# One decoder step on eight cores: per-engine orders as turns, power copies on ScalarE, LayerNorm in place, decay subtraction as a bias

**Profile.** How to read it: one execution, slowest core, us unless ns; L and a number is a source line. 1 busy time by engine, 2 the same in 40 slices (tenths; PEclk the granted TensorE clock), 3 DMA queues, 4 the chain that set the end, 5 groups by cost and what they waited for, 6 DMA issues and landing times.

```text
span 3162.8 us, 51571 instructions; the slowest of 8 cores (3126.9 to 3162.8 us)
## 1 busy us (share of the span) xinstructions
PE 2422.1 (77%) x15866; PEld 1362.6 (43%) x15866; DVE 1889.4 (60%) x2989; ACT 1428.8 (45%) x2310; POOL 1208.3 (38%) x1530
## 2 busy tenths in 40 slices
PE   0677667987985798769965889669957996796697
PEld 0344446843542444335533445335423443444344
DVE  1587775347568767665578647665587653425633
ACT  1455564336545655454355544455365642212211
POOL 1234432134354525552345224453455344213213
PEclk9788886688996899889986999889977998796697
DMA  8355646554870576436631466447722665686495
GB/s 163 64 92 98 118 88 160 143 101 68 126 115 11 95 128 122 98 63 117 107 65 29 86 116 117 87 77 128 118 45 53 117 125 144 136 161 151 110 173 117
DMA packets 124631, 334.75 MB, mean 106 GB/s; under 512 B 14896, under 2 KB 16688, under 8 KB 124208
## 3 DMA queue, kind: packets, MB, share of 16 engines
q0 software_dynamic: 69840, 232.88, 44.9%
q1 hardware_dynamic: 54528, 98.59, 11.1%
HBM read 537.08 MB, written 28.62 MB: 179 GB/s over the span
## 4 chain that ended last, share of the span: by engine, by line
PE 53%; DVE 18%; issue 12%; ACT 8%; DMA 4%; POOL 4%; DVEq 1%; ACTq 0%; SPq 0%; POOLq 0%
PE ps L937 17%; PE ps L958 8%; PE ps L782 7%; PE ps L848 3%; DMA XR<-x_p 3%; DVE H L1330 3%; PE ps L906 3%; DVE F L1336 3%; DVE T L1330 3%; DVE big L1330 2%; PE ps L1029 2%; PE ps L1056 2%; PE ps L840 2%; POOL Pt L1723 2%; PE ps L799 1%
## 5 line engine op out<-in xcount | busy, mean ns | idle before, releaser
L937 PE MATMUL ps<-uf,ws 128*128 128x512 bf16 x2816 | 662.1, 386 | 26.6 <-ACT uf L1222 9.4
L782 PE MATMUL ps<-u,ws 128*128 128x512 bf16 x1536 | 424.4, 428 | 48.6 <-DVE y L1336 12.9
L937 PEld LDWEIGHTS ps<-uf,ws 128*128 128x128 bf16 x2816 | 271.9, 99 | 338.4 <-issue 56.1
L1336 DVE SCALAR_TENSOR_TENSOR F<-F,convw 128x512 f32<-128x512 f32 x384 | 378.8, 986 | 28.2 <-DVE F L1333 0.5
L1169 ACT ACTIVATE H<-ps 128x512 bf16<-128x512 f32 x384 | 227.6, 593 | 317.9 <-PE ps L840 252.1
L1330 DVE TENSOR_TENSOR big<-T,ps 128x512 bf16<-128x512 f32 x176 | 120.9, 687 | 327.9 <-PE ps L937 297.3
L958 PE MATMUL ps<-big,ws 128*128 128x512 bf16 x1408 | 313.8, 379 | 3.6 <-DVE big L1330 3.5
L840 PE MATMUL ps<-H 128*128 128x128 bf16 x1280 | 140.0, 240 | 196.2 <-DVE H L1444 90.1
L1330 DVE TENSOR_TENSOR H<-H,ps 128x512 bf16<-128x512 bf16 x384 | 260.1, 677 | 39.3 <-PE ps L850 24.3
L1444 DVE CAST H<-ps 128x512 bf16<-128x512 f32 x256 | 175.7, 686 | 171.0 <-PE ps L848 169.7
L782 PEld LDWEIGHTS ps<-u,ws 128*128 128x128 bf16 x1536 | 159.5, 108 | 250.0 <-issue 133.3
(11 more groups left out here) (254 smaller groups left out, 4486.7 us busy)
## 6 DMA issues: line engine op xcount, KB each, us to landing
ws<-w_upp POOLq DMA_DIRECT2D x176, 512.0 KB, 7.7
ws<-w_inp POOLq DMA_DIRECT2D x96, 512.0 KB, 7.4
ws<-w_dnp POOLq DMA_DIRECT2D x128, 352.0 KB, 5.8
ws<-ada_wp POOLq DMA_DIRECT2D x48, 512.0 KB, 7.0
XR<-x_p SPq DMA_DIRECT2D x64, 256.0 KB, 6.1
Pt<-crow_d SPq DMA_DIRECT2D x64, 256.0 KB, 5.2
big<-S_in SPq DMA_DIRECT2D x64, 256.0 KB, 4.0
ws<-w_outp POOLq DMA_DIRECT2D x32, 512.0 KB, 6.5
```

The costliest lines, as they stand in the source:

```text
L782: ins = pe.matmul(pt, wt[:, k, hh_(step % 2)], u_t[:, k, :], start=(k == 0), stop=(k == KC - 1))
L937: ins = pe.matmul(pt, wt[:, k, hh_(0 if kind == "ug" else 1)], uf[:, k, :], start=(k == 0), stop=(k == KC - 1))
L1336: return v.scalar_tensor_tensor(out=out, in0=in0, scalar=scalar, in1=in1, op0=op0, op1=op1)
```

**Timings so far.**

| what | value |
|---|---|
| time, median of 3 | 3160.68 us (3155.4 to 3170.49) |
| profiled execution: its time, and its span | 3165.03 us, 3162.8 us |
| spans of the cores | 3126.9 to 3162.8 us |
| TensorE (PE) busy | 2422.1 us, 77% |
| VectorE (DVE) busy | 1889.4 us, 60% |
| ScalarE (ACT) busy | 1428.8 us, 45% |
| GpSimd (POOL) busy | 1208.3 us, 38% |
| chain that ended last | PE 53%, DVE 18%, issue 12%, ACT 8%, DMA 4%, POOL 4% |

**Reference program.**

```python
# every sub-layer f, with shift, scale and gate from the condition c
u = y * (1 + scale) + shift
y = layer_norm(DN_ALPHA * y + gate * f(u), ln_g, ln_b)

# gated delta rule, per chunk (CHUNK = 64 in the reference, 128 in the kernel)
g = cumsum(g)
decay = exp(where(tri, g[:, None] - g[None, :], -inf))
A = where(strict, (kb @ k.T) * decay, 0)
sol = triangular_solve(A + I, [v * beta, kb * exp(g)])      # solved in the kernel by powers of A
attn_local = where(tri, (q @ k.T) * decay, 0)
v_new = val - kc @ S
o = qd @ S + al @ v_new
S = S * gl + kd.T @ v_new

# causal conv on q, k, v
y = silu(sum(ext[:, j:j + L] * w[j] for j in range(4)))

# pool mixer, windows 2, 4, 8, 16
pooled = window_sum / count - u
```

**Patch.**

- The positions and offsets are gone. Each engine's order is a string with one letter for a step, and the steps of each kind are taken in their sequence.
- The powers `p2` to `p5` get a matmul of 128 columns of their own, ahead of the sum's, and are copied out of PSUM by ScalarE. Before, one matmul of 256 columns made `p` and the summand together, and VectorE copied `p`.
- LayerNorm works in `y` itself; `mean*rstd` lies in a PSUM bank. The next sub-layer's input is computed straight from the normalised value, with gain and shift folded into its scale and bias, ahead of the write of `y`.
- The subtraction of the decay column is the bias of ScalarE's exponential, which becomes four instructions of 128 columns.
- Smaller: the pool mixer's division is fused into its subtraction, the convolution starts with its last tap, and the mask of the next sample is made one sample ahead.

```diff
 PD_STEPS = ["tr", "pK", "trA", "q1", "p1"]
 for _l in range(1, 5):
-    PD_STEPS += [f"q{_l + 1}", f"t{_l}"]
+    PD_STEPS += [f"q{_l + 1}", f"p{_l + 1}", f"t{_l}"]
 PD_STEPS += ["q6", "t5", "t6"]
 RC_STEPS = ["w", "vn", "o", "ds", "ss"]
-LEV_STEPS = ["p1"]
-for _l in range(1, 5):
-    LEV_STEPS += [f"p{_l + 1}", f"t{_l}"]
+P_ON_ACT = (2, 3, 4, 5)
+TAP_ON_ACT = ()
+LEV_STEPS = []
+for _l in range(5):
+    LEV_STEPS += ([] if _l + 1 in P_ON_ACT else [f"p{_l + 1}"]) + ([f"t{_l}"] if _l else [])
 LEV_STEPS += ["t5", "t6"]
-PREP = ("PX", "PY", "P0", "P1", "P2", "L0", "L1", "L2", "L3", "L4", "L5", "L6")
+PREP = ("PX", "P0", "P1", "P2", "L0", "L1", "L2", "L3", "L4", "L5", "L6")
...
-WIN = 100
-
-CHAIN = {'P0': -1, 'P1': 8, 'P2': 17, 'L0': 28, 'L1': 37, 'L2': 44, 'L3': 54, 'L4': 72, 'L5': 83, 'L6': 96, 'R1': 33, 
...
-LAG = {('cum', 'ACT'): 4, ('P1', 'SP'): 20, ('P1', 'DVE'): -5, ('dn', 'ACT'): 15, ('ug', 'ACT'): 2, ('R3', 'DVE'): 5, 
...
+LETTER = {"L0": "D", "L1": "E", "L2": "F", "L3": "G", "L4": "H", "L5": "I", "L6": "J", "P0": "A", "P1": "B", "P2": "C", "PX": "P", "R1": "K", "R2":
...
+TURNS = {
+    "PE": (
+        "mmmmmmmmVVVVVVapppppepppppppmfVmVmppmpfmVpAmCpDKEFpGHVmIVJApLmCMVDNpEFKGmpHmpIpJAmLpCMfDNEFKmmGVHmImJAVLpCMfDpmENpFVKmGpHmIVJALCMDNppEKmFVGp",
...
+    "DVE": (
+        "mmmmmmmmRaccccccccccccccccemhmmccmccmhcBAcDcEmcFcGcHcImcJABmMcDcEOFcGcmHmIJABmMDEOFhmmGHmImJABcMcDhEmcOFcGmcHcIcJABmMcDOEmcFcGcHcmcIcJABcDMm",
...
+def sequences():
+
+    every = {}
+
+    def steps(kind, *ranges):
+        every[kind] = [(kind, *i) for i in itertools.product(*ranges)]
+    for kind in PREP + ("R1", "R2", "R3", "R4", "R5"):
...
-    steps = sorted(placed(), key=lambda x: x[0])
-    at = {}
-    for e in ENGINES:
-        at[e] = [(pos + LAG.get((step[0], e), 0), step) for pos, step in steps]
...
+    kinds = {letter: kind for kind, letter in LETTER.items()}
+    order = {}
+    for engine, turns in TURNS.items():
+        rest = {kind: iter(steps) for kind, steps in sequences().items()}
+        order[engine] = [next(rest[kinds[letter]]) for letter in "".join(turns)]
...
-    ysum, msq, var, mr = T[:, 0, :], T[:, 3, :], T[:, 1, :], T[:, 2, :]
-    mean = ysum
+    ysum, msq, var = T[:, 0, :], T[:, 2, :], T[:, 1, :]
+    mean, mr = ysum, PS[BANK_LQ]
...
                 w.wait_ge(*A_LEV.at(u, l))
                 if l < 6:
-                    w.wait_ge(*V_LEV.at(u, f"p{l}"))
+                    w.wait_ge(*p_done(u, l))
                     for hh in range(4):
                         ins = pe.matmul(PS[3][:, hh_(hh)], p_l(l)[:, hh, :], q_l(l)[:, hh_(hh)], start=True, stop=True)
                     ins.then_inc(PDS.s(u, f"q{l + 1}"))
+                if l < 5:
+                    for hh in range(4):
+                        ins = pe.matmul(PS[4][:, hh_(hh)], q_l(l)[:, hh_(hh)], p_l(l)[:, hh, :], start=True, stop=True)
+                    ins.then_inc(PDS.s(u, f"p{l + 1}"))
                 if l == 1:
                     w.wait_ge(*V_TA.at(u))
                 else:
                     w.wait_ge(*V_LEV.at(u, f"t{l - 1}"))
                 for hh in range(4):
-                    if l < 5:
-                        ins = pe.matmul(psPT[:, hh * 256:(hh + 1) * 256], q_l(l)[:, hh_(hh)], pt_tile(l)[:, hh * 256:(hh + 1) * 256], start=True, stop=True)
-                    else:
-                        ins = pe.matmul(PS[l - 1][:, hh_(hh)], q_l(l)[:, hh_(hh)], t_l(l - 1)[:, hh, :], start=True, stop=True)
+                    ins = pe.matmul(PS[4 if l == 5 else 5][:, hh_(hh)], q_l(l)[:, hh_(hh)], t_l(l - 1)[:, hh, :], start=True, stop=True)
                 ins.then_inc(PDS.s(u, f"t{l}"))
...
             if dc == 0 and L:
-                w.wait_ge(*V_LN.at(L - 1, "var"))
+                w.wait_ge(*V_LF.at(L - 1))
...
-            act.activation(out=dec[:, b % 2, 0, :], in_=pt[:, 0:64], func=AF.Copy).then_inc(A_CUM.s(b, "c"))
+            act.activation(out=dec[:, b % 2, 0, :], in_=pt[:, 0:64], func=AF.Copy, scale=-1.0).then_inc(A_CUM.s(b, "c"))
...
-                w.wait_ge(*V_X.at(u))
-                act.activation(out=Xt, in_=Xt, func=AF.Exp).then_inc(A_DEC.s(u, "DT"))
+                w.wait_ge(*A_CUM.at(b, "c"))
+                w.wait_ge(*G_X2.at(u))
+                for hh in range(4):
+                    nc_ = dec[:, b % 2, 0, n * 16 + 4 * g + hh:n * 16 + 4 * g + hh + 1]
+                    ins = act.activation(out=Xt[:, hh_(hh)], in_=Xt[:, hh_(hh)], func=AF.Exp, bias=nc_)
+                ins.then_inc(A_DEC.s(u, "DT"))
...
                 act.activation(out=q_l(l + 1), in_=PS[3], func=AF.Copy).then_inc(A_LEV.s(u, l + 1))
+                if l + 1 in P_ON_ACT:
+                    w.wait_ge(*PDS.at(u, f"p{l + 1}"))
+                    act.activation(out=p_l(l + 1), in_=v4(PS[4]), func=AF.Copy).then_inc(A_P.s(u, l + 1))
...
+        def norm_mod(L, k):
+            b, l, j = L // 4, (L % 4) // 2, L % 4
+            if j not in (0, 2):
+                return
+            w.wait_ge(*V_LF.at(L, k))
+            w.wait_ge(*V_CG.at(0))
+            if l == 1:
+                w.wait_ge(*dready(("po", b, 7)))
+            elif b:
+                w.wait_ge(*dready(("uu", 2 * b - 1, FC - 1)))
+            else:
+                w.wait_ge(*V_S.at(0, "bg"))
+                w.wait_ge(d_sv, 48)
+            act.activation(out=uf[:, k, :], in_=y[:, k, :], func=AF.Identity, bias=cfb[:, j, k:k + 1], scale=cfs[:, j, k:k + 1]).then_inc(A_UF.s(2 * b + l, k))
+
         def norm_out(L, k):
             b, l, i = L // 4, (L % 4) // 2, L % 2
             gt, bt = (lng, lnb) if L % 4 == 3 else (lngA, lnbA)
             w.wait_ge(*V_LF.at(L, k))
-            act.activation(out=y[:, k, :], in_=f_tile(k), func=AF.Identity, bias=bt[:, l, i, k:k + 1], scale=gt[:, l, i, k:k + 1]).then_inc(A_LY.s(L, k))
             if i == 0:
-                w.wait_ge(*V_MOD.at(47))
-                w.wait_ge(*A_LY.at(L, k))
-                if l == 1:
-                    w.wait_ge(*dready(("po", b, 7)))
-                elif b:
-                    w.wait_ge(*dready(("uu", 2 * b - 1, FC - 1)))
-                else:
-                    w.wait_ge(*V_S.at(0, "bg"))
-                    w.wait_ge(d_sv, 48)
-                act.activation(out=uf[:, k, :], in_=y[:, k, :], func=AF.Identity, bias=modp(l, 3, k), scale=modp(l, 4, k)).then_inc(A_UF.s(2 * b + l, k))
+                w.wait_ge(*A_UF.at(2 * b + l, k))
+            elif l == 0:
+                w.wait_ge(*A_PM.at(b, k))
+            act.activation(out=y[:, k, :], in_=y[:, k, :], func=AF.Identity, bias=bt[:, l, i, k:k + 1], scale=gt[:, l, i, k:k + 1]).then_inc(A_LY.s(L, k))
...
-            w.wait_ge(*A_LY.at(4 * b + 1, k))
-            act.activation(out=pm_tile(k, 0)[:, 15:15 + TB], in_=y[:, k, :], func=AF.Identity, bias=modp(1, 0, k), scale=modp(1, 1, k)).then_inc(A_PM.s(b, k))
+            w.wait_ge(*V_LF.at(4 * b + 1, k))
+            w.wait_ge(*V_CG.at(0))
+            act.activation(out=pm_tile(k, 0)[:, 15:15 + TB], in_=y[:, k, :], func=AF.Identity, bias=cfb[:, 1, k:k + 1], scale=cfs[:, 1, k:k + 1]).then_inc(A_PM.s(b, k))
...
+            for j, (l, i, lm, ksc, ksh) in enumerate(((0, 0, 0, 4, 3), (0, 1, 1, 1, 0), (1, 0, 1, 4, 3))):
+                tt(cfs[:, j, :], mod[:, lm, ksc, :, 0], lngA[:, l, i, :], ALU.mult).then_inc(V_CG.s(0, f"s{j}"))
+                tt(cfb[:, j, :], mod[:, lm, ksc, :, 0], lnbA[:, l, i, :], ALU.mult).then_inc(V_CG.s(0, f"m{j}"))
+                w.wait_ge(*V_CG.at(0, f"m{j}"))
+                tt(cfb[:, j, :], cfb[:, j, :], mod[:, lm, ksh, :, 0], ALU.add).then_inc(V_CG.s(0, f"b{j}"))
...
-                w.wait_ge(*A_PRE.at(cvi))
                 w.wait_ge(*G_CI.at(cvi))
-                ts(acc, pre[:, 0:TB], convw[:, c, 0:1], None, ALU.mult).then_inc(V_CV.s(cvi, 0))
-            for i in (1,) if half == 0 else (2, 3):
-                w.wait_ge(*V_CV.at(cvi, i - 1))
+                if j in TAP_ON_ACT:
+                    w.wait_ge(*A_TAP.at(gi, j))
+                else:
+                    conv_free(w, gi, j)
+                    w.wait_ge(*A_PRE.at(cvi))
+                    ts(acc, pre[:, 3:3 + TB], convw[:, c, 3:4], None, ALU.mult).then_inc(V_C0.s(gi, j))
+                    w.wait_ge(*V_C0.at(gi, j))
+            for i in (0,) if half == 0 else (1, 2):
+                if i:
+                    w.wait_ge(*V_CV.at(cvi, i - 1))
...
-            if kind == "PY":
+            if kind == "P0":
                 w.wait_ge(*V_CX.at(b))
-                w.wait_ge(*A_CUM.at(b))
-                w.wait_ge(*G_X2.at(u))
-                tt(v4(Xt), v4(Xt), hcol(b % 2, 0, n, g), ALU.subtract).then_inc(V_X.s(u))
...
             elif kind[0] == "L":
                 l = int(kind[1])
+                if l < 5 and l + 1 not in P_ON_ACT:
+                    w.wait_ge(*PDS.at(u, f"p{l + 1}"))
+                    v.tensor_copy(out=p_l(l + 1), in_=v4(PS[4])).then_inc(V_LEV.s(u, f"p{l + 1}"))
                 w.wait_ge(*PDS.at(u, f"t{l}"))
-                if l < 5:
```

(157 more changed lines are left out.)

98 lines of the change are left out of this document (69 added, 29 removed), and 11 rows, old and new, of tables (LAG, LETTER).

**Forecast.** The prediction took most of the time as TensorE's work, with a sixth to a quarter waiting within reach. Its terms, 60 + 30 + 30 + 10 - 39, gave about 90 us less: 3070 us, between 2985 and 3170.

**Effect.** The edit saved 8.7% of the run time.

The changed kernel took 2887.45 us (median of 4, 2880.74 to 2892.88) against 3163.03 us before: 0.9128 of the time, 95% interval 0.9096 to 0.916. That is 276 us less; 90 us had been forecast, with 2985 us as the lower bound.

The account below looks back on a forecast made before the run.

Parts of the forecast that it names:

- The interleaving: New interleaving of all steps on the engines: counted at 10 us gained.
- The split matmul's cost: On TensorE, two 128-column matmuls replacing one of 256 cost 38 ns more, times 1024: 39 us lost.
- The power levels and VectorE's copies: Shorter chain from power to power, TensorE's 90.1 us wait for VectorE's copies partly removed: 60 us saved.
- Norms and masks: GpSimd's wait for the write of y disappears, 30 us; earlier mask shortens waits around the outer products, 30 us.
- The strongest way to the other side: ScalarE's added work holds back TensorE in 64 units, about 2 us each beyond the chain's saving: near 3200 us; no chance given.

**Why the prediction was wrong.**

The direction was right; the size was not: 90 us were forecast and 276 us came, outside the range.

The main cause of the outcome is the new order of the steps on the engines. With every instruction of the changed kernel but the order of before, the kernel took about 3101 us; with the new order 2887 us. With the power levels of before in both kernels the order was worth 188 us (3122 to 2934 us). So 68 to 78% of the gain is interleaving.

Term by term:

- **The interleaving, 10 us in the prediction, measured 188 to 214 us.** This is the step that failed. The prediction called the waiting, a sixth to a quarter of TensorE's time, the part within reach, and then gave the one edit that moves all of the waiting 10 us, without a reason. It also took TensorE's work for fixed. With the instructions held the same, the new order took 131 us off TensorE's idle time and 74 us off its busy time, with the mean granted clock of the profiled core going from 0.860 to 0.883. The idle time went where a unit's own chain had held TensorE: its waits for ScalarE fell from 296 to 170 us, for VectorE from 336 to 281 us, and those for DMA rose from 40 to 88 us.
- **The split matmul's cost, 39 us in the prediction, measured nothing.** This step failed too, with less weight. It divided the busy time of a group by its count (183.8 us by 1024, 140.0 us by 1280), but these groups of four are separate blocks, and the end of each block overlaps the start of the next, so that each group is charged with the tail of its last matmul. In order of time the matmuls of 256 columns held the next step off for 0.44 us, and the two groups of 128 columns that replaced them for 0.44 us together. The busy time of all level matmuls, with overlaps counted once, was 334.0 us with the levels of before and 328.2 us with the new ones in the old order, and 333.0 and 320.7 us in the new order.
- **The power levels and VectorE's copies, 60 us, less those 39 us: 21 us net, measured 21 us in the old order and 47 us in the new.** That the net came out in the old order is luck: the cost was nothing, and the saving was 21 us and not 60. There the wait for VectorE's copy of p (80.1 us) turned into a wait for ScalarE's (75.4 us), the wait for the copy of q nearly went (41.1 to 3.6 us), and the sum's matmuls waited 18 us more. In the new order the hand-over of p did win: 119.5 us of waiting for VectorE's copies, 49.2 us for ScalarE's.
- **Norms and masks, 30 and 30 us: 60 us, measured 41 us** together with the decay bias, the fused division and the tap, in the old order. The place was right: the stage behind unit 63 went from 534 to 490 us, and the stages with units beside them gained nothing in sum. How the 41 us divide was not measured by a run, but TensorE's waits before the outer products of the sample states fell by 36 us (70.9 to 34.6 us), which leaves little for the norms.
- **The strongest way to the other side, that ScalarE would hold TensorE back by 2 us a unit, did not come.** ScalarE has 203 us more to do and is busy 56% of the span; TensorE waited 49.2 us for its copies of p over 64 units, less than the 90.1 us that it had waited for VectorE's.

Without the interleaving the prediction's terms add up to 81 us; all new instructions in the old order gave 62 us.

What in the order does it is settled for one part. The 512 small float32 matmuls of the sample states used to stand in units 12 to 15, 448 of them in two units. Moved back there in the changed kernel, they cost 47 us, in its trace 58 us in those four units less 9 us gained in the units ahead. The order as a whole took 96 us off block 0, 85 of them in those four units (201 to 116 us). So their place accounts for about half of block 0; some 20 us of the cost go with a lower granted clock in that run: 0.56 in those units, where the kernel with the order of before and the new instructions had 0.67 with the matmuls in the same units, and the changed kernel 0.73. How much of the block's gain is theirs in the old order is therefore not exact. The other half, and the 99 us of blocks 1 to 3, were not traced to any kind of step. Putting the recurrent steps of a unit into the phase of the new order, in the old order, made the kernel about 140 us slower; so that phase by itself is not it, and which moves carry the rest stays open. Nor was an old order tried whose offsets had been fitted to the new instructions; part of the 214 us may be that misfit, but the 188 us, with the levels of before, holds less of it.

**What to carry to other kernels.**

When a change rewrites the order of in-order engines, do not size that as a remainder: look at the bottleneck's idle time, and at its granted clock too. Here the order alone was worth 188 to 214 us, of them 131 us of 692 us idle and 74 us of busy time, while all new instructions together gave 62 us without it. Do not price a matmul by the busy time of its group divided by the count where groups overlap: the split priced at 39 us cost nothing. Look where long runs of small work of one kind stand: the same 512 matmuls cost 47 us more when put back into a few units. And move steps together: shifting one chain of steps against a schedule made for another place cost 140 us, and an edit to the instructions (here 21 us) can be worth more (47 us) in another order.
